# First weight tiles by rows over four banks, sums of squares on GpSimd, and four smaller moves, in a two-layer decoder step

**Profile.** The page is one execution under the profiler, slowest core; times in us unless marked ns, Lnnn a source line. Parts: engine busy times, 40 slices in busy tenths (PEclk is TensorE's granted clock), DMA queues, the critical chain, the costliest instruction groups (busy, mean ns, idle before and its releaser), DMA issues.

```text
span 912.7 us, 21404 instructions
## 1 busy us (share of the span) xinstructions
PE 900.1 (99%) x7922; PEld 841.6 (92%) x7922; DVE 647.6 (71%) x1449; ACT 454.4 (50%) x900; POOL 193.8 (21%) x321
## 2 busy tenths in 40 slices
PE   8999999999999999999999999999999999999997
PEld 8999998888888799999999999898888878999996
DVE  6999776777666467656769996676776575775674
ACT  6444665565543444344553447664654445344352
POOL 0200000237658400000000000013574780000000
PEclk9999999999999999999999999999999999999998
DMA  8752995736979884333665586766559899445321
GB/s 320 303 202 106 400 404 208 277 142 197 314 228 291 267 325 164 139 140 112 270 241 190 219 320 265 293 269 257 184 181 292 256 276 317 181 163 205 141 94 52
DMA packets 66360, 209.96 MB, mean 230 GB/s; under 512 B 12193, under 2 KB 49777, under 8 KB 56273
## 3 DMA queue, kind: packets, MB, share of 16 engines
q1 hardware_dynamic: 57200, 187.67, 56.2%
q0 software_dynamic: 8912, 20.92, 7.2%
q10 hardware_dynamic: 144, 0.01, 0.0%
HBM read 202.58 MB, written 41.36 MB: 267 GB/s over the span
## 4 chain that ended last, share of the span: by engine, by line
PE 90%; DMA 3%; SPq 3%; DVE 1%; issue 1%; ACT 1%; DVEq 0%; ACTq 0%
PE bank L1054 65%; PE bank L1318 8%; PE bank L1067 4%; SPq L880 2%; DMA big<-in_w_tok 2%; PE bank L1196 1%; PE bank L1188 1%; PE bank L1352 1%; PE bank L1225 1%; PE bank L1238 1%; PE bank L1449 1%; DMA big<-in_w_gate 1%; DMA x<-in_x 1%; PE bank L1251 1%; PE bank L1420 1%
## 5 line engine op out<-in xcount | busy, mean ns | idle before, releaser
L1832 DVE TENSOR_TENSOR big_r<-big,paged_r 128x1024 fp32r<-128x1024 f32 (+1 forms) x160 | 194.6, 1221 | 74.3 <-ACT paged_r L1586 73.4
L1054 PE MATMUL bank<-xnT_high_r,big_r 128*128 128x288 f32 x768 | 226.0, 294 | 0.0
L1054 PE MATMUL bank<-xnT_high_r,paged_r 128*128 128x288 f32 x704 | 212.6, 302 | 0.0
L1054 PE MATMUL bank<-xnT_r,paged_r 128*128 128x288 f32 x704 | 207.7, 295 | 0.0
L1586 ACT ACTIVATE paged_r<-big 128x1024 fp32r<-128x1024 f32 (+1 forms) x160 | 166.8, 1049 | 7.9 <-DMA big<-in_w_tok 3.3
L1054 PE MATMUL bank<-short_r,big_r 128*128 128x288 f32 x568 | 167.5, 295 | 0.0
L1054 PEld LDWEIGHTS bank<-xnT_high_r,big_r 128*128 128x128 f32 x768 | 144.5, 188 | 0.0
L1054 PEld LDWEIGHTS bank<-xnT_high_r,paged_r 128*128 128x128 f32 x704 | 132.0, 187 | 3.9 <-issue 2.0
L1054 PE MATMUL bank<-short_r,paged_r 128*128 128x288 f32 x440 | 131.0, 298 | 1.5 <-DVE big_r L1832 0.8
L1054 PEld LDWEIGHTS bank<-xnT_r,paged_r 128*128 128x128 f32 x704 | 132.3, 188 | 0.0
L1054 PE MATMUL bank<-kvp_r,paged_r 128*128 128x288 f32 x440 | 130.4, 296 | 0.0
(11 more groups left out here) (356 smaller groups left out, 1813.8 us busy)
## 6 DMA issues: line engine op xcount, KB each, us to landing
big<-in_w_tok SPq DMA_DIRECT2D x13, 2048.0 KB, 9.3
big<-in_w_feat SPq DMA_DIRECT2D x12, 2048.0 KB, 8.5
big<-in_w_gate SPq DMA_DIRECT2D x10, 2048.0 KB, 8.4
out_kept_dil<-in_cache_dil SPq DMA_DIRECT2D x16, 1020.0 KB, 13.4
paged<-in_pool SPq DMA_DIRECT2D x218, 64.0 KB, 4.0
big<-in_w_up SPq DMA_DIRECT2D x12, 1024.0 KB, 8.7
paged<-in_pool POOLq DMA_DIRECT2D x166, 64.0 KB, 5.1
big<-in_kv_win SPq DMA_DIRECT2D x4, 2048.0 KB, 9.1
```

The source lines that it names most:

```text
L1054: last = mm(out, l, r, start=(c == 0 and i == 0), stop=(c == n - 1 and i == 2))
L1832: v.tensor_tensor(l_part[:, rest], full[:, rest], h_part[:, rest].bitcast(FP32), ALU.subtract)\
```

**Timings so far.**

| | us |
|---|---|
| median of 3 runs | 912.4 |
| lowest and highest run | 911.21, 918.83 |
| the profiled execution | 915.02 |
| its span, first to last instruction | 912.7 |

**Task.**

```python
h = rms_norm(x, norm_g) @ w_in            # D_MODEL 1024, one combined input projection
# rms_norm: y = x * rsqrt(mean(x * x) + 1e-6) * g
# h is split into q, k, v of a dilated attention (A), a gated short convolution (B),
# q, k, v of a sparse attention (C: compressed, selected and window branch), gates
m = (sigmoid(g0) * ((o_a * silu(z_a)) @ w_up_a) + sigmoid(g1) * ((o_b * silu(z_b)) @ w_up_b)
     + sigmoid(g2) * ((o_c * silu(z_c)) @ w_up_c))
x = x + m @ w_out
```

**Modification.**

- The first four tiles (layer 0) run row by row. Their weights lie in HBM a second time in that order (`w_first`), are loaded in six pieces between the pieces of x, and PE takes 12 matmuls per row, over four banks: two of the projection's and two of the scores'. ACT and DVE round and split a row of four tiles (128 x 512) at a time. The second load of weights comes in quarters.
- In layer 0 the squares are added on POOL, with four slots instead of two for the squares; the sum matmul stands after tile 4 instead of after tile 3, and the first three turns of keys stand one or two tiles later.
- POOL's late constants wait for the third load of weights instead of the second. The copies of caches that SP issues begin one load later.
- The norm factor is turned from rows that POOL lays out, by seven transposes, after tile 24 in layer 0 (before: 5) and after tile 14 in layer 1 (before: 2).
- The new values of three branches and the window stand side by side, so that one transpose turns them. Copies that stacked them go; the store of new values is four stores.
- The first gate tile's weights come in four quarters. Of the last kind of pages POOL loads 24 of 32.

The core of the diff:

```diff
+        if (layer, i) == (0, 0):
+            out += tile_splits(4) + [("square", 6), ("square", 7)] + tile_splits(5)
...
+            if (layer, i) == (0, 4):
+                out += [("root",), ("rots",)]
...
-        if i == (2 if layer else 5):
+        if i == (14 if layer else 24):
             out.append(("rnt",))
...
-    starts = [start(0, i) for i in range(KT)]
-    out = sum(starts[0:2], []) + [(0, ("firsthalf",))] + sum(starts[2:4], []) + halves(0, 0) + sum(starts[4:], []) + [(0, ("square", 0))] + halves(0, 1)
-    out += [(0, ("square", 1)), (0, ("square", 2)), (0, ("round", ("tok", 0), 2))]
+    out = []
+    for c in range(KT):
+        out += start(0, c) + [(0, ("square", z)) for z in {2: (0, 1)}.get(c, ())] + [(0, ("first", c))]
+        out += [(0, ("square", c - 2))] * (c >= 4)
...
+    squared_x = [PT[:, i // 2, 3 * P * (i % 2):3 * P * (i % 2 + 1)] for i in (0, 2, 1, 3)]
...
+        mine = range(HALF * key[3], HALF * (key[3] + 1))
+        if key[0:3] == ("slc", 1, 1):
+            return [i for i in mine if (i % 4 != 3) == (z == 0)]
         n = POOL_PAGES_FIRST if key[0:3] == ("cmp", 0, 0) else POOL_PAGES
-        return [i for i in range(HALF * key[3], HALF * (key[3] + 1)) if (i % 2 == 0 and i < 2 * n) == (z == 0)]
+        return [i for i in mine if (i % 2 == 0 and i < 2 * n) == (z == 0)]
...
+    FIRST_ROWS = ((0, 1), (1, 2), (2, 3), (3, 4), (4, 6), (6, 8))
...
+            def load_first(i):
+                cols = slice(512 * FIRST_ROWS[i][0], 512 * FIRST_ROWS[i][1])
+                sp.dma_start(bigb(("tok", 0))[:, cols], a["w_first"][:, cols]).then_inc(first_in[i], 16)
+
+            def load_second(q):
+                sp.dma_start(split_part(bigb(("tok", 1)), ("tok", 1), q), split_part(a["w_tok"][0, 1], ("tok", 1), q))\
+                    .then_inc(second_in[q], 16)
 
             load_x(0)
-            load_first_half(0, first_of_all_in)
+            load_first(0)
+            load_first(1)
             load_x(1)
-            load_first_half(1, first_in[0])
-            sp.wait_ge(x_in[0], 16)
-            load_x(2)
-            load_x(3)
-            load_first(1)
-            sp.wait_ge(x_in[2], 16)
             load_first(2)
             load_first(3)
+            load_x(2)
+            load_first(4)
+            load_x(3)
+            load_first(5)
+            load_second(0)
             for dst, src in CONSTS:
...
                         if page_key == ("slc", 1, 0, 1):
-                            sp.dma_start(bigb(FIRST)[:, 2048:4096], a["w_gate"][layer, 0, 0][:, 2048:4096])\
-                                .then_inc(first_half_in[1], 16)
+                            load_first_gate(2)
+                            load_first_gate(3)
...
-            pool.wait_ge(*BIG.is_full(("tok", 1), 0))
+            Now.layer = 0
+            for i in range(KT):
+                s = ("square", i)
+                pool.wait_ge(*squared.at(s))
+                if i == 0:
+                    nc.gpsimd.tensor_copy(total[:, 0:T], squared_x[0][:, 0:T]).then_inc(*summed.inc(s))
+                else:
+                    pool.wait_ge(*summed.at(("square", i - 1)))
+                    nc.gpsimd.tensor_tensor(total[:, 0:T], total[:, 0:T], squared_x[i % 4][:, 0:T], ALU.add)\
+                        .then_inc(*summed.inc(s))
+            pool.wait_ge(*BIG.is_full(("tok", 2), 0))
...
+                elif k == "rnt":
+                    pool.wait_ge(*inverted.at(("root",)))
+                    fresh = rnB[0:1, SEQ:T].unsqueeze(1).to_broadcast([1, P // NS, NS])
+                    nc.gpsimd.tensor_copy(rn_rows[:, 0:P].rearrange("p (j t) -> p j t", t=NS), fresh)
+                    for c in range(STEP):
+                        one = by_class(rnB[0:1, 0:SEQ])[:, c, :].unsqueeze(1).to_broadcast([1, 2, CLASS])
+                        last = nc.gpsimd.tensor_copy(rn_rows[:, P * (c + 1):P * (c + 2)].rearrange("p (h m) -> p h m", h=2), one)
+                    last.then_inc(*by_row_ready.inc("all"))
...
+                    pe.wait_ge(*by_row_ready.at("all"))
+                    rows = [rnB[0:1, 0:P], rnB[0:1, P:SEQ]] + [rn_rows[:, P * i:P * (i + 1)] for i in range(STEP + 1)]
+                    transposes(s, [(tr(s)[:, i:i + 1], z) for i, z in enumerate(rows)])
...
+                elif k == "first":
+                    c = s[1]
+                    four = [("proj", q) for q in range(4)]
+                    pe.wait_ge(*first_rounded.at(s))
+                    pe.wait_ge(*x_split.at(("start", c)))
+                    for z in (xg_high, xg_low):
+                        for q in range(4):
+                            mm(proj_bank(four[q])[:, 0:T], first_high[:, c, q, :], z[:, c, :], start=(c == 0 and z is xg_high),
+                               stop=False)
+                    pe.wait_ge(*first_split.at(s))
+                    for q in range(4):
+                        last = mm(proj_bank(four[q])[:, 0:T], first_low[:, c, q, :], xg_high[:, c, :], start=False,
+                                  stop=(c == KT - 1))
+                        if c == KT - 1:
+                            last.then_inc(*proj_ring(0, four[q]).fill(four[q]))
...
+                        sources = [v_fresh] if j == 3 else \
+                            [v_near[:, mine], v_far[:, P * c:P * (c + 1)], v_far[:, P * (c + 1):P * (c + 2)], v_win[:, mine]]
+                        transposes(s, [(tr(s)[:, P * i:P * (i + 1)], z) for i, z in enumerate(sources)])
...
+                    slots = 2 if layer else 4
+                    if i >= slots:
+                        act.wait_ge(*summed.at(("square", i - slots if layer == 0 else max(i - 2, 1))))
...
+                            f(v_stack, tr(s)[0:3 * NS, 0:P], ACT.Identity, scale=rn[0:3 * NS, 2:3])
+                            last = f(v_new[:, VCOL["win"]:VCOL["win"] + P], tr(s)[3 * NS:P, 0:P], ACT.Identity,
+                                     scale=rn[3 * NS:P, 2:3])
...
+                elif k == "first":
+                    c = s[1]
+                    act.wait_ge(first_in[[first <= c < end for first, end in FIRST_ROWS].index(True)], 16)
+                    f(first_high[:, c, :, :], first_raw[:, c, :, :], ACT.Copy).then_inc(*first_rounded.inc(s))
...
+                elif k == "first":
+                    c = s[1]
+                    dve.wait_ge(*first_rounded.at(s))
+                    v.tensor_tensor(first_low[:, c, :, :], first_raw[:, c, :, :], first_high[:, c, :, :].bitcast(FP32), ALU.subtract)\
+                        .then_inc(*first_split.inc(s))
...
-                    if (layer, i) == (DEPTH, KT - 1):
+                    if layer == 0 or (layer, i) == (DEPTH, KT - 1):
                         continue
...
+    A["w_first"] = A["w_tok"][0, 0].reshape(P, 4, KT, P).transpose(0, 2, 1, 3).reshape(P, 4 * D_MODEL)
```

More of the change, by code:

```diff
@@ L43 @@
 POOL_PAGES_FIRST = 8
-NEW_STORES = 3
+NEW_STORES = 6
 PAST = 1024
@@ L270, in steps @@
                 out.append((kind, NORM_AT[z]))
-        if i in ROPE_AT:
-            out.append(("rope",) + ROPE_AT[i])
+        places = ROPE_AT if layer else ROPE_LATER
+        if i in places:
+            out.append(("rope",) + places[i])
         if i == TILES.index(("cmp", 1)):
@@ L560, in trunk_program @@
     in_turn_bank = lambda s: s[0] == "kc" or s == ("impsum", 0)
+    in_score_bank = lambda layer, s: layer == 0 and s in (("proj", 2), ("proj", 3))
     for layer, s in ALL:
         k = s[0]
-        if k in ("proj", "gc", "feat", "gkc", "kc", "vc", "gate", "up", "down", "imp", "impsum") and not in_turn_bank(s):
+        if in_score_bank(layer, s):
+            sc_keys.append((layer, s))
+        elif k in ("proj", "gc", "feat", "gkc", "kc", "vc", "gate", "up", "down", "imp", "impsum") and not in_turn_bank(s):
             pj_keys.append((layer, s))
@@ L593, in trunk_program @@
     ob = lambda k: ps[6 + O.buf(k)]
+    proj_ring = lambda layer, s: SC if in_score_bank(layer, s) else PJ
+    proj_bank = lambda s: (sc if in_score_bank(Now.layer, s) else pj)(s)
     ring_for = lambda s: TR if in_turn_bank(s) else PJ
@@ L814, in big_used @@
         if kind == "tok":
-            return PJ.is_full(("proj", 4 * key[1] + 3), layer)
+            last = ("proj", 4 * key[1] + 3)
+            return proj_ring(layer, last).is_full(last, layer)
         if kind == "feat":
@@ L978, in _ @@
                         sp.dma_start(long[:, :], a["w1"][layer]).then_inc(*w1_in.inc("all"))
-                    if n_copies < len(copies) and key not in (("tok", 0), ("tok", 1)):
+                    if n_copies < len(copies) and key not in (("tok", 0), ("tok", 1), ("tok", 2)):
                         for _ in range(3 if kind == "feat" else 2):
@@ L1020, in _ @@
                     n_stores += store(o["values_prompt"][layer], v_prompt, stored)
-                    n_new += store(o["values_new"][layer], v_new)
+                    for i in range(len(A_TYPES)):
```

(15 more changed lines are left out.)

157 lines of the change are left out of this document (57 added, 100 removed).

**Forecast.** TensorE (PE), busy 900.1 of 912.7 us, was taken as the bound, with VectorE close behind; 3.7 + 0.2 + 0.7 + 1.3 + 0.6 = 6.5 us less, from the 912.4 median to 905.9; about 0.8 chance between 903.9 and 911.0.

**After the run.** New time over old: 0.994, so faster.

| | before | changed |
|---|---|---|
| median of 9 runs, us | 914.9 | 909.2 |
| lowest and highest | 911.2, 920.4 | 908.3, 911.1 |
| the profiled execution, its span | 915.02, 912.7 | 911.06, 909.4 |
| a second profile of each, its span | 913.9 | 907.7 |

The ratio of the times is 0.994 (95% interval 0.992 to 0.996): about 5.5 us less, or 3.7 to 7.3. It is within 1%, as the likeliest chance had it, inside the stated range, and near the 6.5 us of the sum. The 905.9 itself was missed by 3.3 us: it stood on the 912.4 of three runs, and nine runs of the kernel before have a median of 914.9. They matter, since the first profile of the changed kernel fell on its slowest execution.

The account below looks back on a forecast made before the run.

Parts of the forecast that it names:

- four signs of being wrong: PE stalled at the sum matmul by POOL; PE awaiting DVE, tiles 8-27; first gate tile behind a landing; clock rise moved.
- The start, -3.7: First four tiles row by row: tile 7 starts 4.2 us sooner, less 0.5 for DVE's wait for tile 6.
- rival (c): Start: the clock rises sooner, at 7.5, so the four tiles end 1.4 us sooner; 904.5 us, chance 0.12.
- rival (b): First projection: DVE becomes the bound, so the start wins 2.7 and not 3.7; 906.9 us, chance 0.12.
- 2.7 + 1.8 = 4.5 just covers 4.2: DVE's 2.7 us lead at tile 26 plus its reciprocal 1.8 sooner covers PE's 4.2 us gain at tile 7.
- Squares on GpSimd: Layer 0's eight square additions move from DVE to POOL: total ready at 21 to 22, needed at 24.1, no stall.
- rival (a): POOL's sum comes late and stalls PE's sum matmul: in part 908.3 us, chance 0.18; in full 915.3, chance 0.05.
- Norm factor, -0.2: Seven one-column transposes add 0.54 in layer 0; layer 1 saves 0.74; POOL's one-row copies (0.5 to 3 us) are hidden.
- New values, -0.7: One transpose of new values instead of four saves about 0.35 us in each of two layers; eviction cut in two costs nothing.
- Gate quarters, -1.3: First gate tile: the first quarter lands at 303.6, 2.1 us sooner, so PE's 1.4 us idle goes; bound 0 to 1.4.
- Last pages, -0.6: Nine pages fewer on SP's queue let the next gate weight go out 5.8 us sooner; between 0 and -0.8.
- the wait goes: PE's 0.65 us wait at 332.63 for the next gate weight disappears when SP issues nine pages fewer.

Follow-up runs that it names:

- e3: Changed kernel with the norm factor's five one-row copies made by ScalarE instead of GpSimd (POOL): 908.39 us, against 909.12 for the changed kernel beside it.
- e4: Changed kernel with layer 0's squares added on VectorE again instead of POOL: 908.19 us (907.2 to 908.5), 0.9 less than the changed kernel.
- e6: Changed kernel with the new values as before (four transposes, one eviction, two stacking copies, one store): 908.67 us (908.3 to 909.6).
- e7: Changed kernel with the first gate tile's weights in two halves again instead of quarters: 909.54 us (908.4 to 910.8) against 909.12.
- e9: Kernel before with only the new sharing of the last pages (POOL loads 24 of 32): 913.86 us, ratio 0.9995 (0.9977 to 1.0013).
- e8: Changed kernel with the last pages shared as before (15 and 17 of 32): 912.07 us (908.9 to 915.9).
- e10: Changed kernel with last pages shared as before and VectorE evicting the first up tile before splitting the next gate weight's first quarter: 911.84 us (909.6 to 917.1).

**Why the prediction was right.**

The number held: 5.5 us (3.7 to 7.3) for 6.5. Its terms did less well, and that their sum came out near is in part luck: the start, the values and, as far as can be told, the quarters brought less than was written for them, and the pages, taken out last, more. Three of its four signs of being wrong appeared: the clock rose at another time, PE waited behind VectorE between tiles 8 and 27, and in the first profile the gate tile still stood behind a landing. The upper end of its range is 910.6 by the terms named there (905.9 + 2.4 + 1.0 + 1.3), not 911.0; 909.2 lies below both.

*The start, -3.7: measured -2.8.* The rows did what the forecast said, and better, since the clock rose sooner, rival (c). PE was 5.3 us ahead at tile 7, not 4.2. Then rival (b) took it back: of 5.3 us 2.3 are left at tile 27. Of the 3.0 that are missing 0.5 are the seven transposes, 2.1 the four waits, and 0.4 a second matmul behind each wait that starts 0.1 late. The step that failed is "2.7 + 1.8 = 4.5 just covers 4.2". The 1.8 became 2.9 (reciprocal at 24.28 for 27.17). The 2.7 was read at the wrong dependence, the split of weights. The first thing for which PE waits on VectorE is another: ScalarE rounds a piece of the normalised input (for the later feature and gate tiles) that VectorE has just made, and the eviction that frees PE's bank stands behind it. In the kernel before:

```profile
88.07 0.45 ACT L1522 ACTIVATE xnT_high_r<-xnT 128x288 fp32r<-128x288 f32 x1 [3.01 <-DVE xnT L1814]
88.42 0.39 ACT L1537 ACTIVATE oT_a<-bank 128x288 f32<-128x288 f32 x1
```

That eviction ends at 88.81 and PE's next tile starts at 89.90 (the table of tiles above runs in steps of 3.2): a lead of 1.1 us, not 2.7. And VectorE was held up by POOL: 0.6 by the one-row copies (e3), and by the adds as much as they saved (e4). 5.3 - 2.9 - 1.1 + 0.6 = 1.9 to wait; the four waits of the profile have 2.1.

*Squares on GpSimd.* The adds took 0.8 alone and up to 1.5 beside VectorE, the total stood at 20.4, PE asked at 23.1: a little sooner than forecast, and rival (a) did not come. What the forecast left out is the other direction: it asked what VectorE does to POOL. The earlier trace rows has only a VectorE operation that began first, and that one lost nothing.

*Norm factor, -0.2: measured -0.24.* 0.52 added in layer 0, 1.28 removed and 0.52 added in layer 1. But "hidden" for POOL's copies was wrong by 0.6 (above).

*New values, -0.7: measured 0* (e6). The transposes save 0.28 and 0.19; the failed step is "one eviction is cut in two: nothing". Two evictions take 0.72 for 0.68, and 0.5 comes back as a wait at 117.5.

*Gate quarters, -1.3.* In the traces the wait of 1.4 is 0.6 once and nothing once. Halves put back cost 0.4, inside the spread (e7). How much is the quarters' and how much a landing's luck stays open; the landings of all profiles (e7) speak for the quarters.

*Last pages, -0.6.* Alone no gain can be told (e9: 0.5, between -1.2 and 2.1); taken out last they cost 3.0 (e8) and 2.7 (e10). One account fits both. SP's queue issues one transfer behind another from about 270 us, so the gate weight is issued at 317.3 and 317.6 before, and with the old shares still at 316.8 (e8) and 315.5 (e10), although PE comes 3.6 us sooner to that place: there PE waits for it. The sum added the gains ahead of that place in full and took "the wait goes" at the 0.65 that stood before. Both hold only because the queue was emptied by more than 0.65: that was the part on which much of the others rested, and the text did not say so. Nor did the wait go altogether: 0.74 in the changed kernel's first profile, and 0.3 to 0.6 in three of the other nine with the new shares, for 0.65, 1.5, 3.4 and 1.0 in the four with the old ones.

**What to carry over.**

Before gains ahead of a shared resource are added up, see what the resource does when its user comes sooner: here a queue that issued one transfer behind another moved by 0.5 to 2 us when its user came 3.6 us sooner, and the rest passed only once it was shortened too. When an engine with 98% busy time stands behind the bound, look for the dependence with the least lead, evictions queued behind roundings among them, rather than for the first one that comes to mind. An operation moved to POOL need not be free for VectorE: price the move by VectorE's rows that begin while a POOL operation runs, and put relief for an engine in pieces no longer than the gaps of the one that takes it.

**What the runs showed of the hardware.**

- VectorE's two-input operations beside a POOL add take 1.07 us for 0.51 and 1.30 for 0.69; beside POOL copies of one partition, 0.84 for 0.75 and 1.32 for 1.23. Those that began ahead of the add kept their time (0.68 at 13.46, 1.21 in the earlier trace rows).
- The granted clock reads 1.00 over the first 12 us of both kernels, though the matmuls' spacing halves there (0.21 to 0.11 among the matmuls of ones in the changed kernel, 0.24 to 0.13 at 10.86 before); behind the holes of e8 and e9 it reads 0.50 with the same slow spacing of 0.24. At the start only the spacing tells, and the lower clock that the prediction reads there is read from it alone.
- The same transfer of the same program took 13.1 and 12.7 us to land (second gate weight, before), and 15.3 and 15.8 (changed, issued 5 and 8 us earlier). It landed at 330.35 and 330.34 before, and at 327.69 and 325.02 changed: what counts is when it lands, and that was the same twice in one program and 2.7 us apart in the other.
